# Hymba layer on eight cores: drive matrices on VectorE in three passes, piece 7 prepared ahead of the taps, Toeplitz loads in halves, u rows behind piece 5

**Trace summary.** The page is one execution under the profiler, slowest core; times in us unless marked ns, Lnnn a source line. Parts: engine busy times, 40 slices in busy tenths (PEclk is TensorE's granted clock), DMA queues, the critical chain, the costliest instruction groups (busy, mean ns, idle before and its releaser), DMA issues. The chain is left out here.

```text
span 479.1 us, 5959 instructions; the slowest of 8 cores (467.6 to 479.1 us)
## 1 busy us (share of the span) xinstructions
PE 428.7 (89%) x2112; PEld 297.8 (62%) x2112; DVE 353.7 (74%) x565; ACT 239.9 (50%) x420; POOL 141.8 (30%) x162
## 2 busy tenths in 40 slices
PE   0999999897999989889899969999698998699994
PEld 0878677676888878767644564566455856344441
DVE  2826999799555788887889868884758578889542
ACT  3647755659565442323535427951330168787221
POOL 0004116222334343277669990000000024050000
PEclk9999999999899999999999979999887579699999
DMA  8888748385687522041022695203222103810051
GB/s 191 309 293 241 212 135 287 84 267 181 215 258 213 156 77 90 0 122 55 0 91 88 135 93 137 89 0 117 47 47 66 42 26 110 326 48 0 10 192 64
DMA packets 29573, 61.25 MB, mean 128 GB/s; under 512 B 14728, under 2 KB 16552, under 8 KB 28136
## 3 DMA queue, kind: packets, MB, share of 16 engines
q1 hardware_dynamic: 29544, 60.87, 43.2%
HBM read 55.10 MB, written 4.59 MB: 125 GB/s over the span
## 5 line engine op out<-in xcount | busy, mean ns | idle before, releaser
L925 PE MATMUL all_acc<-past_w_hi,past_x_hi 128*128 128x512 f32 x176 | 72.9, 414 | 11.6 <-DVE past_w_lo L778 11.3
L287 PE MATMUL all_acc<-all_weights 128*128 128x512 f16 x312 | 73.1, 394 | 5.4 <-DVE all_weights L258 5.4
L582 DVE TENSOR_TENSOR past_x_lo<-all_weights,past_x_hi 128x1024 fp32r<-128x1024 f32 x32 | 41.3, 1292 | 43.7 <-ACT past_x_hi L447 43.3
L925 PE MATMUL all_acc<-past_w_lo,past_x_hi 128*128 128x512 f32 x176 | 69.7, 396 | 0.0
L925 PE MATMUL all_acc<-past_w_hi,past_x_lo 128*128 128x512 f32 x176 | 69.7, 396 | 0.0
L447 ACT CAST past_x_hi<-all_weights 128x1024 fp32r<-128x1024 f32 x32 | 33.4, 1044 | 52.9 <-PE all_acc L925 20.6
L287 PEld LDWEIGHTS all_acc<-all_weights 128*128 128x128 f16 x312 | 31.1, 102 | 44.7 <-issue 12.6
L250 ACT ACTIVATE all_weights<-all_weights,all_gain_scaled 128x256 f16<-128x256 f32 x56 | 26.1, 502 | 50.0 <-DVE all_top L238 26.9
L925 PEld LDWEIGHTS all_acc<-past_w_hi,past_x_hi 128*128 128x128 f32 x176 | 33.8, 192 | 19.1 <-issue 11.9
L258 DVE SCALAR_TENSOR_TENSOR all_weights<-all_weights,all_gain_scaled 128x256 f16<-128x256 f32 x56 | 38.4, 731 | 7.5 <-ACT all_weights L250 7.4
L925 PEld LDWEIGHTS all_acc<-past_w_hi,past_x_lo 128*128 128x128 f32 x176 | 33.7, 191 | 7.5
(11 more groups left out here) (330 smaller groups left out, 861.2 us busy)
## 6 DMA issues: line engine op xcount, KB each, us to landing
all_weights<-in_x_t SPq DMA_DIRECT2D x32, 512.0 KB, 6.2
all_weights<-in_x_tok SPq DMA_DIRECT2D x32, 512.0 KB, 5.3
all_weights<-in_w SPq DMA_DIRECT2D x7, 1024.0 KB, 7.6
all_weights<-in_w_out SPq DMA_DIRECT2D x1, 2560.0 KB, 9.0
past_u<-in_w SPq DMA_DIRECT2D x4, 512.0 KB, 9.9
own_cos<-in_x_tok SPq DMA_DIRECT2D x4, 512.0 KB, 7.7
out<-own_sin SPq DMA_DIRECT2D x8, 256.0 KB, 2.1
all_weights<-in_w_out SPq DMA_DIRECT2D x1, 1536.0 KB, 8.7
```

The source lines that it names most:

```text
L287: last = nc.tensor.matmul(out, w[:, k, c0:c0 + P], x[:, k, :], start=m == 0, stop=m == last_step)
L582: nc.vector.tensor_tensor(x_lo[:, t % 3], raw[t % 3], x_hi[:, t % 3], SUB).then_inc(lo_ready, 1)
L925: last = nc.tensor.matmul(acc[t % 3], x[:, t % 3, k, :], w[:, k, :], start=m == 0, stop=m == len(steps) - 1)
```

**Starting point.**

| what | value |
|---|---|
| measured time, median | 483.37 us |
| profiled execution: its own time | 480.89 us |
| span of its slowest core (core 5) | 479.1 us |
| spans of the eight cores | 467.6 to 479.1 us |
| mean granted TensorE clock of the cores | 0.941 to 0.973 of full |
| TensorE busy over the span | 428.7 us (89%) |
| VectorE busy | 353.7 us (74%) |
| ScalarE busy | 239.9 us (50%) |
| GpSimd busy | 141.8 us (30%) |
| GpSimd's 24 instructions for the drive matrices | 253.7 to 284.3 us |
| two projection tiles (48 matmuls) from 286.87 us | 10.53 us |
| piece 5's transfer | issued 263.6 us, squared from 279.5 us |
| VectorE idle ahead of piece 5's scale | 3.90 us, to 283.05 us |
| VectorE's second scan, from its first copy to its last product | 360.75 to 366.25 us |

**Computes.**

```python
def reference(x, norm_g, w_in, ...):                 # x: 1 x 4096 x 1024, float32
    z = _rmsnorm(x, norm_g) @ w_in
    u, g_ssm, q, k, v, g_attn = split(z)
    # S5: 32 groups x 16 channels, 64 complex states each: s_t = a s_(t-1) + B u_t, y = Re(C s) + D u,
    # gelu, sigmoid GLU
    y_ssm = _s5_branch(u, ...) * silu(g_ssm)
    # 8 q heads, 2 kv heads, window of 2 chunks of 64, sinks, relative-position bias
    y_attn = _swa_branch(q, k, v, sinks, rel_bias) * silu(g_attn)
    return _rmsnorm(x + concat([y_ssm, y_attn]) @ w_out, final_norm_g)
```

**Patch.** The waits and calls are put in another order and some work moves to another engine; what is computed stays.

- SyncE waits for piece 5's landing before it sends the eight transfers of the own u rows, and sends the eight bias transfers after piece 7 instead of ahead of piece 6.
- The drive matrices are made by VectorE in two products and one sum over all 4096 elements, with piece 4's scale ahead of the sum; GpSimd only waits for them and then fills the Toeplitz tile with zeros.
- Piece 7 is squared before tile 9 is moved, its energy is spread behind drive quarter 1, and its halves are made behind the first scan and two of the eight tap copies; taps 0 and 1 move ahead of tile 12.
- The Toeplitz transfers are made in two halves of 16 groups, each with its own semaphore; outputs(0) stands behind turns 3 and 4.

```diff
@@ -1167,7 +1168,7 @@
             hi_ready, lo_ready, last_gate, y_scale_ready, y_hi_ready, y_lo_ready = self.sem(
                 ctx, "hi_ready", "lo_ready", "last_gate", "y_scale_ready", "y_hi_ready", "y_lo_ready")
             y_unscaled = self.sem(ctx, "y_unscaled")
-            top_ps, last_top_ps = j_ps[:, 1, 0:1], acc[:, 1, 0:1]
+            top_ps = j_ps[:, 1, 0:1]
             bound_ps, glu_top_ps = acc[:, 1, 0:3 * P], acc[:, 0, 0:1]
             attn_bound_ps, out_top_ps = acc[:, 1, 3 * P:4 * P], y_ps[:, 1, 0:1]
             o_ps = (y_ps[:, 0], y_ps[:, 1], d_ps[:, 0], d_ps[:, 1])
@@ -1195,19 +1196,11 @@
                 sp.dma_start(self.lines, line[:, :].unsqueeze(1).to_broadcast([HEADS, CHUNK, LINE])).then_inc(lines_out, 16)
                 sp.wait_ge(proj_done, last_use(2) + 1)
                 self.load_piece(sp, 5)
+                sp.wait_ge(self.piece_loaded[5], 16)
                 sp.wait_ge(self.u_stored, 16 * 4)
                 for j in range(STEP):
                     sp.dma_start(self.u_own[j * GROUP:(j + 1) * GROUP, :, :],
                                  self.u_t[:, j, :].rearrange("(g h) k -> h g k", h=GROUP)).then_inc(self.u_loaded, 16)
-                sp.wait_ge(lines_out, 16)
-                for kv in range(2):
-                    for r in range(2):
-                        rows = slice(64 * r, 64 * r + 64)
-
-                        src = bass.AP(self.lines.tensor, self.lines.offset + (kv * 4 + r) * CHUNK * LINE + 63,
-                                      [[LINE - 1, 64], [2 * CHUNK * LINE, 2], [1, P]])
-                        for e in range(2):
-                            sp.dma_start(self.bias[rows, kv, 2 * e:2 * e + 2, :], src).then_inc(bias_in, 16)
                 sp.wait_ge(proj_done, last_use(3) + 1)
                 self.load_piece(sp, 6)
 
@@ -1218,12 +1211,23 @@
                 sp.wait_ge(proj_done, last_use(4) + 1)
                 self.load_piece(sp, 7)
                 sp.dma_start(mask[:, :], i["mask"]).then_inc(mask_loaded, 16)
+                sp.wait_ge(lines_out, 16)
+                for kv in range(2):
+                    for r in range(2):
+                        rows = slice(64 * r, 64 * r + 64)
+
+                        src = bass.AP(self.lines.tensor, self.lines.offset + (kv * 4 + r) * CHUNK * LINE + 63,
+                                      [[LINE - 1, 64], [2 * CHUNK * LINE, 2], [1, P]])
+                        for e in range(2):
+                            sp.dma_start(self.bias[rows, kv, 2 * e:2 * e + 2, :], src).then_inc(bias_in, 16)
                 sp.wait_ge(proj_done, last_use(6) + 1)
                 sp.dma_start(w_out_parts[:, 2:2 + early_rows, :], i["w_out"][:, 0:early_rows]).then_inc(w_out_early, 16)
-                sp.wait_ge(taps_ready, 1)
-                for j in range(1, STEP):
-                    sp.dma_start(toeplitz[j * GROUP:(j + 1) * GROUP, :, j * GROUP:], taps[:, :, 0:P - j * GROUP]).then_inc(
-                        tz_loaded, 16)
+                for x in range(2):
+                    sp.wait_ge(taps_ready, x + 1)
+                    gs = slice(x * GROUPS // 2, (x + 1) * GROUPS // 2)
+                    for j in range(1, STEP):
+                        sp.dma_start(toeplitz[j * GROUP:(j + 1) * GROUP, gs, j * GROUP:], taps[:, gs, 0:P - j * GROUP]).then_inc(
+                            tz_loaded[x], 16)
 
                 def load_y(q):
                     if q == 0:
@@ -1315,6 +1319,8 @@
                     kind, q = turns[n]
                     if n >= 2:
                         pe.wait_ge(j_used, n - 1)
+                    if n == 1:
+                        pe.wait_ge(self.piece_scale, 7)
                     pe.wait_ge(*((drive_moved, q + 1) if kind == "d" else (spread, q + 1)))
                     x = drive[q % 2] if kind == "d" else sin_part[q % 2]
                     nc.tensor.matmul(j_ps[:, n % 2, :], self.cst[:, TURN:TURN + P], x.rearrange("p g k -> p (g k)"), start=True,
@@ -1323,7 +1329,8 @@
                 def outputs(q):
                     if q == 0:
                         pe.wait_ge(taps_moved, GROUPS // 4)
-                        pe.wait_ge(tz_loaded, 16 * (STEP - 1))
+                    if q % 2 == 0:
+                        pe.wait_ge(tz_loaded[q // 2], 16 * (STEP - 1))
                     pe.wait_ge(state_ready, q + 1)
                     if q >= 2:
                         pe.wait_ge(y_moved, q - 1)
@@ -1435,21 +1442,22 @@
                 project(10)
                 drive_quarter(0)
                 drive_quarter(1)
+                self.spread_energy(pe, 7, top_ps)
                 project(11)
                 turn(0)
+                tap(0)
+                tap(1)
                 project(12)
-                pe.wait_ge(moved, 12)
-                self.spread_energy(pe, 7, last_top_ps)
                 turn(1)
                 turn(2)
                 drive_quarter(2)
-                for n in range(GROUPS // 4):
+                for n in range(2, GROUPS // 4):
                     tap(n)
                 drive_quarter(3)
                 project(13)
-                outputs(0)
                 turn(3)
                 turn(4)
+                outputs(0)
                 outputs(1)
                 turn(5)
                 turn(6)
@@ -1493,6 +1501,8 @@
                     p, kind, c = uses[n]
                     unscale, frm = self.top[:, p, 4:5], acc[:, n % 2, :]
                     act.wait_ge(proj_done, n + 1)
+                    if n == 13:
+                        act.wait_ge(taps_ready, 2)
                     if kind == "q":
                         last = nc.scalar.activation(self.q[:, :, c, :], frm.rearrange("p (c x) -> p c x", x=CHUNK), ACT.Copy, scale=unscale)
                     elif kind == "k":
@@ -1564,16 +1574,16 @@
                 for n in range(GROUPS // 4):
                     move_in(n)
                 sines()
+                self.square_piece(act, 7)
                 move(9)
                 self.piece_hi(act, 6)
                 move(10)
-                self.square_piece(act, 7)
                 move_drive(0)
                 move_drive(1)
                 move(11)
+                self.piece_hi(act, 7)
                 move(12)
                 move_drive(2)
-                self.piece_hi(act, 7)
                 self.square_weights(act, out_weights, slice(0, early_rows), 0, w_out_early)
                 move(13)
                 move_drive(3)
@@ -1670,6 +1680,20 @@
                     self.scale_piece(v, p, top_ps)
                     self.piece_lo(v, p)
 
+                def drive_powers(between):
+
+                    g_in = w_in[:, :, :].rearrange("p g (j h) -> p g j h", h=GROUP)
+                    other = toeplitz[:, :, :].rearrange("p g (j h) -> p g j h", h=GROUP)
+                    full = [P, GROUPS, STEP, GROUP]
+                    b_re, b_im = (self.bb[:, n].unsqueeze(2).to_broadcast(full) for n in range(2))
+                    falling = pw[:, 0:STEP, :, :].rearrange("p l x g -> p x g l")[:, :, :, ::-1]
+                    re, im = (falling[:, x].unsqueeze(3).to_broadcast(full) for x in range(2))
+                    tt(g_in, b_re, re, MUL)
+                    tt(other, b_im, im, MUL)
+                    between()
+                    nc.vector.tensor_tensor(g_in, g_in, other, ADD).then_inc(g_ready, 1)
+                    v.wait_ge(g_ready, 1)
+
                 def output_powers(between):
 
                     ct, cts = (self.bc[:, n].unsqueeze(2).to_broadcast([P, GROUPS, STEP + 1, GROUP]) for n in (2, 3))
@@ -1696,15 +1720,19 @@
                     tt(skip_eye[:, :, :], self.ident[0:GROUP, 0:GROUP].unsqueeze(1).to_broadcast(full),
                        skip[:, :].unsqueeze(2).to_broadcast(full), MUL)
 
-                def move_taps():
-
-                    v.wait_ge(tz_zeroed, 1)
-                    for n in range(GROUPS // 4):
+                def move_taps(ns):
+
+                    if ns[0] == 0:
+                        v.wait_ge(tz_zeroed, 1)
+                    for n in ns:
                         v.wait_ge(taps_done, n + 1)
                         nc.vector.tensor_copy(taps[:, 4 * n:4 * n + 4, :], y_ps[0:GROUP, n % 2, :].rearrange(
                             "p (g x) -> p g x", x=P)).then_inc(taps_moved, 1)
-                    v.wait_ge(taps_moved, GROUPS // 4)
-                    nc.vector.tensor_tensor(taps[:, :, 0:GROUP], taps[:, :, 0:GROUP], skip_eye[:, :, :], ADD).then_inc(taps_ready, 1)
+
+                def add_skips(x):
+                    gs = slice(x * GROUPS // 2, (x + 1) * GROUPS // 2)
+                    v.wait_ge(taps_moved, (x + 1) * GROUPS // 8)
+                    nc.vector.tensor_tensor(taps[:, gs, 0:GROUP], taps[:, gs, 0:GROUP], skip_eye[:, gs, :], ADD).then_inc(taps_ready, 1)
 
                 def angles():
 
@@ -1816,11 +1844,15 @@
                 v.wait_ge(line_done, 1)
                 nc.vector.tensor_copy(line, y_ps[0:HEADS, 0, 0:LINE]).then_inc(line_ready, 1)
```

(37 more changed lines are left out.)

**After the run.** New time over old: 0.9523, so faster.

| | before | after |
|---|---|---|
| median of the times | 482.66 us | 458.38 us (457.00 to 460.57, 11 runs) |
| ratio, 95% interval | | 0.9523 (0.9489 to 0.9556) |
| span of the slowest core | 479.1 us | 457.4 us |
| spans of the eight cores | 467.6 to 479.1 us | 447.6 to 457.4 us |
| mean granted clock of the cores | 0.941 to 0.973 | 0.977 to 0.995 |

The kernel is 4.8% faster; forecast were 12 us, measured are 24.3 between the medians and 21.7 between the two profiled spans. The changed kernel was measured once more later, beside the experiments: 458.58 us.

The account below looks back on a forecast made before the run. TensorE was taken to bound 250 to 400 us, with its waits and the low clock behind them; 5.4 + 1.8 + 1 + 1.9 + 1.5, about 11.5, kept as 10, plus 2 for the clock: 483.4 - 12 = 471.5 us, range 465 to 478.

Parts of the forecast that it names:

- 2 us for the clock on the slowest core: Slowest core's turns behind the 1.9 us wait run at half clock, 3.75 us the pair; if that stops, 2 us taken.
- 1.9 us for the wait: Two outputs put between turns 4 and 5 hide VectorE's 6.4 us scan, saving TensorE 1.9 us.
- The wait for piece 7, 5.4 us, and the tile behind it at 5.3 us instead of 7.1: TensorE's wait for piece 7's lower halves goes, 5.4 us; the projection behind it falls from 7.1 to about 5.3, 1.8 us.
- VectorE's three passes, 4.4 us each, paid back by faster rows: VectorE takes on 13 us, regains about 9 with GpSimd silent (rows 0.44 us, not 1.2); its 3.9 us idle takes the rest.
- Piece 5's energy, 1 us: Of TensorE's 4.0 us wait for piece 5's energy only 1 us counted, as piece 4's upper halves trail the drive matrices.
- an earlier start of the turns, 1.5 us: An earlier piece 6 and start of the turns give about 1.5 us.
- Discounting 11.5 to 10 us for what is given back later: Of the summed gain of about 11.5 us, 10 us kept on an undisturbed core.
- The slower side, passes of 6 us each and a clock that falls in the same place: Strided VectorE passes delay output powers and every scan by 5 us or more, clock falls likewise: 488 us; slower 0.03.

**Why the prediction was right in direction and wrong in size.**

**The main cause.** Before, TensorE's clock stood at 1.2 GHz behind its waits, and on three of the eight cores it stayed there for some 24 us (365 to 389 us on the slowest, core 5) behind a wait of only 1.95 us, the one for VectorE's second scan. The change takes the waits away and that low clock with them: on the slowest core TensorE has no wait above 0.4 us between 279 and 374 us (before there were 5.4, 1.8 and 1.9 us there, and 4.0 just ahead). Of the 21.7 us between the spans of the slowest core, 479.1 and 457.4 us, 12.7 lie between the end of the last projection tile (tile 13) and the end of the last outputs: 44.3 us before, 31.6 after. The other five cores, at the low clock for 3.4 us or less there, needed 34.6 to 35.4 us before, so the low clock alone was worth some 9 us on the slowest cores. 7.1 us lie between the first drive quarter and the end of tile 13, 4.7 ahead of the drive quarter and 1.0 in the first stage; 3.8 were lost again behind the outputs.

Runs with one part put back bear this out. With the first outputs put back ahead of turns 3 and 4 the wait of 1.95 us came back on all eight cores, three of them fell to 1.2 GHz behind it, and the kernel took 465.6 us, 7.1 more. With piece 7's lower halves back behind the taps it took 3.3 us more, with both together 13.3, with the u rows and the drive matrices together 2.6. With the kernel before and its two waits filled by unused matmuls no core fell behind the second one. The dearest single part to take out again is one that the forecast gave no term to, the Toeplitz transfers in two halves: with these alone made whole the kernel took 472.8 us, 14.3 more, because TensorE waited 5.4 us for their landing and all eight cores then ran at 1.2 GHz for over 10 us. These parts sum to more than the gain, so they cannot be added up. That any one wait in the stretch lets the low clock in would explain it; no run shows it alone.

**The step that failed: 2 us for the clock on the slowest core.** The forecast named this mechanism, that the slowest core's turns ran at half clock behind the 1.9 us wait and that this might stop, and put 1.9 us for the wait and 2 for the clock. Measured were 12.7 us in that stretch on the slowest core, some 9 of them by the clock. The forecast priced the pair of turns that its row showed (3.75 us), but behind it the outputs and the first scores ran at half clock too. On the median core, which had not stayed at the low clock there, the stretch went from 35.4 to 31.6 us. The wait itself went to 0.3 us. So the mechanism was right and the size was not.

**The wait for piece 7, 5.4 us, and the tile behind it at 5.3 us instead of 7.1: right, with some luck.** From the first drive quarter to the end of tile 13 the slowest core gained 7.1 us against the 7.2 of the sum; the halves were ready 7 us ahead of their tile, where the forecast said 10. What the forecast never asked is what would end the wait of the next work. The rows were there: seven Toeplitz transfers, issued from 342.09 to 352.27 us in the kernel before, the last of them landing 3.7 us after its issue (the queue's row, then the last issue with its size and us to landing).

```profile
342.09 10.18 SPq L1225 DMA_DIRECT2D own_toeplitz<-own_toeplitz  x7
```

```profile
own_toeplitz<-own_toeplitz SPq DMA_DIRECT2D x1, 32.0 KB, 3.7
```

The last one landed at 355.05 us, and the first outputs began at 355.14, so they could not have begun earlier however early tile 13 was. In the kernel before with its two waits filled tile 13 did run in 5.34 us, and the kernel took the same time (ratio 0.9999, 0.9942 to 1.0055), as the outputs then waited 1.8 us for the Toeplitz matrices. The gain came because the change also halves these transfers; with them whole, all its other parts together gave 5.3 us (478.1 to 472.8). This omission does not explain why the gain was larger than forecast, it would have made it smaller.

**VectorE's three passes, 4.4 us each, paid back by faster rows: right.** They took 4.43, 4.42 and 4.43 us; the eight rows of piece 4's lower halves went from 9.46 us to about 4. With the matrices back on GpSimd alone the kernel took 459.6 us, 1.1 more, so the place of the drive matrices is nearly neutral, as forecast.

**Piece 5's energy, 1 us, and an earlier start of the turns, 1.5 us: too small.** Up to the first drive quarter the slowest core gained 4.7 us and the median core 6.2. The wait for the energy fell from 4.0 to 1.3 us, and on seven of eight cores the halo and the tiles 7 and 8 then kept the full clock (on core 5 it was still at 1.2 GHz for some 3 us). The wait for ScalarE while the drive matrices are turned, 2.2 us on core 5 and up to 3.8 us on others, fell to 0.8; it stood in the same list of waits and was not counted. The reason given for piece 5, that the u rows no longer share its transfer, was also only half right: with the u rows sent at once the wait stayed 1.3 us, and only with the drive matrices back on GpSimd as well did it return to 3.4.

**Discounting 11.5 to 10 us for what is given back later: right in kind.** On core 5 the gain was 25.6 us at the first GLU matmul and 20.7 at the output projection; there is a new wait of 1.9 us of the output weights' energy for ScalarE, with the late weights landing after 14.1 us instead of 9.0. On the median core it was 17.7 and 17.2. So 17.2 us reached the end on the median core, not 10.

**The slower side, passes of 6 us each and a clock that falls in the same place: neither came.** The clock page of the Trainium skill, TensorE: Matmul & The Clock Gate, section "HAM oscillation — how this bites in real kernels", tells of a kernel in which the work behind each wait for a transfer starts at the low clock. The trace with whole Toeplitz transfers agrees: behind the wait of 5.4 us two quarters of outputs took 13.7 us instead of 7.1.

**Not settled.** Why a wait of 1.9 us was followed by a long stretch of low clock on three cores and not on five, in the same program and at the same place, no run here tells. Nor does one tell whether the first stage gained: its end came 1.0 us earlier on core 5 and 2.0 by the medians in the profile after, without any change to it, and the experiments' profiles scatter by more than 1 us there. The bias transfers, which the change sends later, were never put back, so their share is open.

**What to carry to other kernels.**

Where a wait is removed, ask at once what the next instruction waits for, a transfer above all, and move that ahead in the same change; here waits replaced by work gained nothing, as the work behind them then waited for a transfer. Price a wait of TensorE as its length plus what the work behind it loses at half clock, follow that low clock through the rows of the slowest core to its end, and count it in full when the metric is the slowest of many cores. Undo the parts of a bundled change one at a time: the part that looked like housekeeping was worth 14 us with the rest in place.

**What the runs showed of the hardware.**

- A wait of only 1.8 to 2.0 us was followed by 1.2 GHz on three of eight cores, and in another kernel on six of eight. It lasted some 10 us in one (core 1, 350 to 360 us at 0.53) and 20 us or more in another (core 7, 350 to 370 us at 0.50), with TensorE shown busy all the time behind the wait.
- Behind 5.4 us of waiting, a tile of 24 matmuls of 512 columns took 7.1 us on core 5, 1.8 more than at the full clock, while outputs and turns took 8.1 us more (13.7 and 3.4 us instead of 7.1 and 1.9). The same wait thus cost 7 us in one place and over 13 in another.
- Fourteen Toeplitz transfers of half the size kept SyncE's queue busy for 10.98 us, seven whole ones for 10.2 us: halving cost the queue next to nothing, and the first seven halves had landed 7.0 us after the first was issued, the seven whole ones 13.0 us after.
